# Moving a head's gates and sums into the head ahead of it, and spreading the projection units between the levels

## The edit

`start` is split: `gates` (ACT) and `bounds`, `keys`, `queries` (DVE) of head h+1 run inside the body of head h, in front of its final merge, and `sums` follows that merge. The sigmoid of the output gate moves into `gates` of the next head, and the finish of head h-1 moves behind the operand of level 1 of head h. The decayed queries `QE`, which lay in `lf`, get a home in the space of the step-size tables of the scan stage, now one tensor `tok`. On TensorE the units of the next head stand in turn between the levels: 0 ahead of the diagonal product, 1, 2 and 3 ahead of levels 1, 2 and 3 (the chunk states after 3), 4 ahead of levels 4 and 5, 5 ahead of 6, 6 ahead of the output product, 7 behind it. DVE forms the operands of levels 0 and 1 before it merges the diagonal. `hg_gpsimd` and `hg_sync` are as before. The first head is taken out of DVE's loop.

```diff
@@ -1050,7 +1049,7 @@
         kh = [take(T) for _ in range(2)]
         bh = [take(T) for _ in range(2)]
         qh = take(LAT)
-        QE = [v[:, 0:LAT] for v in lf]
+        QE = [tok[:, LAT * i:LAT * (i + 1)] for i in range(2)]
         Eb = [take(2, LAT) for _ in range(2)]
         KDt = take(2, 5, P)
         Wl = [take(2, LAT) for _ in range(2)]
@@ -1176,22 +1175,27 @@
                 act.wait_ge(s_gmp, 2 * j + b + 1)
                 act.copy((sgm, sgh)[b][j], in_two(bank[b][:, :])).then_inc(s_gc, 1)
 
-            def start(h):
-                act.wait_ge(s_pev, START + 8 * h + 6)
-                act.wait_ge(s_out, START + h)
-                act.wait_ge(s_lw, START + NL * h)
+            def gates(h, before):
+                act.wait_ge(s_pev, START + 8 * h + 5)
                 act.wait_ge(s_b, START + 2 * h)
-                act.wait_ge(s_la, START + (NL + 1) * h)
                 for d in range(2):
                     act.activation(lf[d], pf[d], ACT.Sigmoid)
+                if before is not None:
+                    output_sigmoid(before)
+                act.wait_ge(s_lw, START + NL * h)
+                for d in range(2):
                     act.activation(kh[d], pf[d], ACT.Sigmoid, scale=-1.0).then_inc(s_sg, 1)
                 act.activation(qh, pq, ACT.Sigmoid).then_inc(s_sg, 1)
-                act.activation(sog, pog, ACT.Sigmoid).then_inc(s_sg, 1)
                 act.preload_act_table_set(LOG_EXP)
                 act.wait_ge(s_lbh, h + 1)
-                act.wait_ge(s_sg, 4 * h + 4)
+                act.wait_ge(s_sg, 4 * h + 3)
                 for d in range(2):
                     act.activation(lf[d], lf[d], ACT.Ln, scale=omlh[:, d:d + 1], bias=lbh[:, d:d + 1]).then_inc(s_ln, 1)
+
+            def output_sigmoid(h):
+                act.wait_ge(s_pev, START + 8 * h + 6)
+                act.wait_ge(s_q, h + 1)
+                act.activation(sog, pog, ACT.Sigmoid).then_inc(s_sg, 1)
 
             def end_exps(h, d):
                 act.wait_ge(s_kdd, 2 * h + d + 1)
@@ -1204,50 +1208,66 @@
                 act.wait_ge(s_rsl, h + 1)
                 act.activation(rsd, rsd, ACT.Exp, scale=-0.5).then_inc(s_rsH, 1)
 
+            def level_exp(h, i):
+                act.wait_ge(s_ld, START + NL * h + i + 1)
+                ev = Eb[i % 2].rearrange("p a b -> p (a b)")
+                act.activation(ev, ev, ACT.Exp).then_inc(s_lex, 1)
+
+            def key_copies(h):
+                act.wait_ge(s_kdT, START + h + 1)
+                act.wait_ge(s_kvH, START + h)
+                act.copy(KDt[:, 0, 0:4, :].rearrange("p a b -> p (a b)"), bank[7][:, :])
+                act.copy(KDt[:, 1, 0:4, :].rearrange("p a b -> p (a b)"), bank[6][:, :])
+                act.copy(KDt[:, :, 4, :], bank[5][:, 256:512].rearrange("p (a b) -> p a b", a=2)).then_inc(s_kdc, 1)
+
             def body(h, first, last):
-                start(h)
+                end_exps(h, 0)
+                level_exp(h, 0)
                 if not first:
                     act.wait_ge(s_vc, h)
                     head_unit_copy(act, h, 7)
                     rstd(h - 1)
+                end_exps(h, 1)
+                act.wait_ge(s_out, START + h)
+                for d in range(2):
+                    act.activation(QE[d], bh[d][:, 0:LAT], ACT.Exp).then_inc(s_qee, 1)
+                act.wait_ge(s_chain, START + h)
+                act.activation(etot.rearrange("p a b -> p (a b)"), tot.rearrange("p a b -> p (a b)"), ACT.Exp).then_inc(s_et, 1)
+                level_exp(h, 1)
                 if not last:
                     head_unit_copy(act, h + 1, 0)
-                    head_unit_copy(act, h + 1, 1)
                 else:
                     gate_copy(0, 0)
-                end_exps(h, 0)
-                if last:
                     gate_copy(0, 1)
-                for i in range(NL):
-                    if i == 1:
-                        if not last:
-                            head_unit_copy(act, h + 1, 2)
-                        end_exps(h, 1)
-                        for d in range(2):
-                            act.activation(QE[d], bh[d][:, 0:LAT], ACT.Exp).then_inc(s_qee, 1)
-                        act.wait_ge(s_chain, START + h)
-                        act.activation(etot.rearrange("p a b -> p (a b)"), tot.rearrange("p a b -> p (a b)"), ACT.Exp).then_inc(s_et, 1)
-                    act.wait_ge(s_ld, START + NL * h + i + 1)
-                    ev = Eb[i % 2].rearrange("p a b -> p (a b)")
-                    act.activation(ev, ev, ACT.Exp).then_inc(s_lex, 1)
-                    if i == 1:
-                        act.wait_ge(s_kdT, START + h + 1)
-                        act.wait_ge(s_kvH, START + h)
-                        act.copy(KDt[:, 0, 0:4, :].rearrange("p a b -> p (a b)"), bank[7][:, :])
-                        act.copy(KDt[:, 1, 0:4, :].rearrange("p a b -> p (a b)"), bank[6][:, :])
-                        act.copy(KDt[:, :, 4, :], bank[5][:, 256:512].rearrange("p (a b) -> p a b", a=2)).then_inc(s_kdc, 1)
-                    if last and i in (1, 5):
-                        gate_copy(1, i // 4)
-                    if not last and i in (2, 4, 6):
-                        act.wait_ge(s_q, h + 1)
-                        head_unit_copy(act, h + 1, 2 + i // 2)
+                key_copies(h)
                 if not last:
+                    head_unit_copy(act, h + 1, 1)
+                level_exp(h, 2)
+                if not last:
+                    head_unit_copy(act, h + 1, 2)
+                else:
+                    gate_copy(1, 0)
+                level_exp(h, 3)
+                if not last:
+                    head_unit_copy(act, h + 1, 3)
+                for i in range(4, NL):
+                    level_exp(h, i)
+                if not last:
+                    act.wait_ge(s_q, h + 1)
+                    head_unit_copy(act, h + 1, 4)
+                    gates(h + 1, h)
+                    act.wait_ge(s_q, h + 2)
+                    head_unit_copy(act, h + 1, 5)
                     act.wait_ge(s_vc, h + 1)
                     head_unit_copy(act, h + 1, 6)
+                else:
+                    gate_copy(1, 1)
+                    output_sigmoid(h)
                 act.wait_ge(s_out, START + h + 1)
                 act.wait_ge(s_ohd, START + h)
                 act.activation(sqb, bank[6][:, :], ACT.Square).then_inc(s_sqh, 1)
 
+            gates(0, None)
             body(0, True, False)
             with act.Fori(1, HH - 1) as h:
                 body(h, False, False)
...
                     for d in range(2):
                         mm = pe.matmul(bank[2][:, cs], kh[d][:, cs], qh[:, cs], start=(d == 0), stop=(d == 1))
                 mm.then_inc(s_la, 1)
+                level(h, 0)
+                pe.wait_ge(s_kd, 2 * h + 2)
+                pe.wait_ge(s_ohd, START + h)
+                pe.wait_ge(s_chain, START + h)
+                for d in range(2):
+                    for k in range(5):
+                        ch = ORDER[d][k]
+                        dst = bank[7 - d][:, k * P:(k + 1) * P] if k < 4 else bank[5][:, 256 + d * P:384 + d * P]
+                        mm = pe.transpose(dst, KD[d][:, ch * P:(ch + 1) * P], ident[:, :])
+                mm.then_inc(s_kdT, 1)
+                unit(h, last, 1)
                 if last:
                     early_gate(pe, 1, 0, 0)
-                for i in range(NL):
-                    if i == 1:
-                        pe.wait_ge(s_kd, 2 * h + 2)
-                        pe.wait_ge(s_ohd, START + h)
-                        pe.wait_ge(s_chain, START + h)
-                        for d in range(2):
-                            for k in range(5):
-                                ch = ORDER[d][k]
-                                dst = bank[7 - d][:, k * P:(k + 1) * P] if k < 4 else bank[5][:, 256 + d * P:384 + d * P]
-                                mm = pe.transpose(dst, KD[d][:, ch * P:(ch + 1) * P], ident[:, :])
-                        mm.then_inc(s_kdT, 1)
-                    pe.wait_ge(s_lw, START + NL * h + i + 1)
-                    pe.wait_ge(s_lp, START + (NL + 1) * h + i)
-                    w = Wl[i % 2]
-                    for cc in range(LCH):
-                        mm = pe.matmul(bank[3 - i % 2][:, cc * P:(cc + 1) * P], w[:, 0, cc * P:(cc + 1) * P], w[:, 1, cc * P:(cc + 1) * P],
-                                       start=True, stop=True)
-                    mm.then_inc(s_la, 1)
-                    if i == 3:
-                        pe.wait_ge(s_kdc, h + 1)
-                        pe.wait_ge(s_vc, h + 1)
-                        for d in range(2):
-                            for k in range(5):
-                                dst = bank[(4, 7)[d]][:, k * P:(k + 1) * P] if k < 4 else bank[5][:, d * P:(d + 1) * P]
-                                mm = pe.matmul(dst, KDt[:, d, k, :], Vh[:, ORDER[d][k], :], start=True, stop=True)
-                        mm.then_inc(s_kvH, 1)
```

(152 more changed lines are left out.)

## What the kernel has to compute

```python
qh = silu(q)                                    # per head: key dim 128, value dim 128
log_f = log(lb + (1 - lb) * sigmoid(f))         # one gate for each direction
k = (1 - lb) * sigmoid(-f)
b = cumsum(log_f)                               # inside a chunk
inter = einsum('htk,hkv->htv', q * exp(b), state)
att = einsum('htk,hsk,htsk->hts', q, k, exp(b_t - b_s))     # masked to s <= t
out = inter + einsum('hts,hsv->htv', att, v)
state = exp(b_end) * state + einsum('hsk,hsv->hkv', k * exp(b_end - b), v)
...
oh = rms_norm(o, g_hg_norm) * silu(og)
```

## The kernel as it stood

| what | before |
|---|---|
| median of three runs (lowest to highest) | 2068.09 us (2066.07 to 2069.55) |
| the profiled execution: its time, its span | 2066.07 us, 2064.1 us |
| busy share of the span: PE, DVE, ACT, POOL | 88%, 36%, 22%, 20% |
| mean granted clock of TensorE | 0.944 |
| chain that ended last: PE, DMA, DVE, ACT | 63%, 18%, 8%, 4% |
| first and last level product (L1319) | start at 633.0 us and 1133.0 us |
| idle of PE ahead of L1319, of that put down to DVE's merge (L1430) | 33.3 us, 30.7 us |
| idle of DVE ahead of L1448 put down to ACT's exponent (L1232) | 64.1 us |
| idle of ACT ahead of L1232 put down to POOL's differences (L1161) | 42.4 us |

### Profiler output for the unedited kernel

One profiled execution on the slowest core, in us unless ns is written; L12 is line 12 of the kernel. 1 busy time (PEld: TensorE's weight loads), 2 busy tenths in 40 slices (PEclk: granted clock), 3 DMA queues, 4 the chain that ended last, 5 costly groups with the idle time before them and its releaser, 6 DMA issues.

```text
span 2064.1 us, 18569 instructions
## 1 busy us (share of the span) xinstructions
PE 1810.3 (88%) x7064; PEld 979.6 (47%) x7064; DVE 750.2 (36%) x1148; ACT 445.2 (22%) x713; POOL 413.9 (20%) x464
## 2 busy tenths in 40 slices
PE   6899999999988999999998999999559777888782
PEld 1455555555556667666675444444423333333331
DVE  1524635454456554565557412213311000000003
ACT  2221332415142443243333100002100000000001
POOL 0103222231425532454235000000000000000000
PEclk9999999999999999999999999999669999998997
DMA  7211312213221111111120752503559999999993
GB/s 272 86 60 49 116 55 88 75 48 103 61 62 41 31 41 41 41 41 30 51 81 21 258 170 92 183 0 136 221 241 430 429 429 429 430 429 429 430 404 155
DMA packets 153554, 350.25 MB, mean 170 GB/s; under 512 B 14065, under 2 KB 104394, under 8 KB 140442
## 3 DMA queue, kind: packets, MB, share of 16 engines
q1 hardware_dynamic: 135962, 325.34, 41.4%
q10 hardware_dynamic: 12496, 15.75, 2.2%
q0 software_dynamic: 5040, 8.40, 1.1%
HBM read 346.09 MB, written 13.32 MB: 174 GB/s over the span
## 4 chain that ended last, share of the span: by engine, by line
PE 63%; DMA 18%; DVE 8%; issue 4%; ACT 4%; POOL 2%; SPq 0%; ACTq 0%; POOLq 0%; DVEq 0%
PE bank L710 10%; PE bank L748 5%; PE bank L2130 5%; PE bank L499 5%; DMA arena<-in_w_up_dram 5%; PE bank L1646 5%; DMA arena<-in_w_gate_dram 5%; PE bank L1259 4%; PE bank L1665 3%; PE bank L1648 3%; PE bank L504 3%; PE bank L1319 2%; PE bank L2148 2%; PE bank L495 2%; DMA arena<-acs_dram 2%
## 5 line engine op out<-in xcount | busy, mean ns | idle before, releaser
L710 PE MATMUL bank<-stay,arena 128*128 128x512 f32 (+1 forms) x704 | 243.2, 501 | 9.9 <-DVE arena L935 7.7
L2130 PE MATMUL bank<-arena 128*64 128x512 f32 x832 | 203.7, 647 | 47.7 <-DMA arena<-in_w_up_dram 30.9
L710 PEld LDWEIGHTS bank<-stay,arena 128*128 128x128 f32 x704 | 133.7, 192 | 111.7 <-issue 101.6
L499 PE MATMUL bank<-arena 128*128 128x512 f32 x384 | 168.9, 593 | 1.5 <-ACT stay L611 1.5
L2130 PEld LDWEIGHTS bank<-arena 128*64 128x64 f32 x832 | 71.4, 149 | 178.5 <-issue 176.9
L2192 DVE TENSOR_TENSOR arena<-arena,bank 128x512 f32<-128x512 f32 x17 | 11.7, 688 | 326.0 <-PE bank L2130 326.0
L748 PE MATMUL bank<-arena,stay 128*128 128x512 f32 x256 | 114.0, 595 | 1.4 <-DVE arena L974 1.4
L499 PEld LDWEIGHTS bank<-arena 128*128 128x128 f32 x384 | 72.2, 190 | 85.8 <-issue 85.4
L2045 POOL DMA_INDIRECT y_dram<-arena x17 | 17.2, 1011 | 445.7 <-DVE arena L2199 445.2
L2148 PE MATMUL bank<-arena 128*64 128x512 f32 x384 | 90.1, 624 | 16.5 <-issue 7.8
L1159 POOL TENSOR_TENSOR arena<-arena 128x256 f32<-128x256 f32 x112 | 89.2, 796 | 49.5 <-DVE arena L1449 35.3
(11 more groups left out here) (369 smaller groups left out, 2639.8 us busy)
## 6 DMA issues: line engine op xcount, KB each, us to landing
arena<-in_w_gate_dram SPq DMA_DIRECT2D x26, 2048.0 KB, 26.8
arena<-in_w_up_dram SPq DMA_DIRECT2D x26, 2048.0 KB, 26.0
arena<-in_w_down_dram SPq DMA_DIRECT2D x24, 2048.0 KB, 28.0
arena<-in_w_in_dram SPq DMA_DIRECT2D x58, 512.0 KB, 3.8
arena<-in_w_ada_dram SPq DMA_DIRECT2D x12, 2048.0 KB, 10.9
stay<-in_w_down_dram SPq DMA_DIRECT2D x10, 2048.0 KB, 25.2
stay<-in_w_gate_dram SPq DMA_DIRECT2D x8, 2048.0 KB, 27.0
stay<-in_w_up_dram SPq DMA_DIRECT2D x8, 2048.0 KB, 27.3
```

Source lines behind the costliest of these rows:

```text
L499: mm = pe.matmul(b[:, :], w[:, k, :], src[:, k, 0:LAT], start=(k == 0), stop=(k == KT - 1))
L710: mm = pe.matmul(ps[:, 0:n], w[:, k, :], hT[:, k, o:o + n], start=(k == 0), stop=(k == KT - 1))
L2130: mm = pe.matmul(b[cols, :], xgT[r][:, k, cols], w[u][:, k, :], start=(k == 0), stop=(k == KT - 1))
```

## Timing with the edit

Run time went down by 2.2%.

The changed kernel takes 2021.88 us (median of four runs, 2020.08 to 2024.13) where the kernel before takes 2067.25 us beside it: ratio 0.978, 95% interval 0.9763 to 0.9797, 45 us. The profiled execution took 2020.66 us with a span of 2018.3 us; the mean granted clock rose from 0.944 to 0.955 and TensorE's share of the chain that ended last from 63% to 71%.

A forecast was written before the change was run, and what follows sets the result against it. TensorE was taken to bound the head stage; seven heads at 5.0 us give 35 us and the last head some 8 us, so 43 us reach the end: 2025 us, 8 times in 10 between 2013 and 2046.

The forecast's parts named there:

- A gap ahead of level 1 in every head: Head stage: TensorE idles 3.96 us ahead of level 1 until DVE, whose gates and sums start late, has merged the diagonal.
- a second reason: Between levels 0 and 1 no projection unit stands on TensorE, so nothing there covers the 3.96 us wait.
- A gain of 5.0 us in a middle head: Each of seven heads gains 5.0 us: a gap costing 5.7 us goes, with 0.7 us allowed for a new wait.
- 0.7 us lost because the transposes wait for the finish of the head ahead: Behind level 0, transposes may wait for the previous head's finish, now after level 1's operand on DVE; 0.7 us allowed.
- Seven heads gain alike: All heads but the last, the first included, were counted at the same gain: 7 x 5.0 = 35 us.
- 8 us in the last head: Last head: waits of 3.16 us at level 1 and 3.21 us before its output product go, some 8 us with slow work.
- All of it reaches the end: Stages behind start when the head stage ends, so its whole 43 us gain should shorten the kernel.
- The danger named: Final merge behind next head's keys and queries, with late finish, stops TensorE 8 us a head: 2086 us; slower 0.08.

## Looking back

### Why the prediction was right, and where it missed

The main cause of the 45 us is that ACT and DVE do the gates and sums of a head while TensorE still works on the head ahead: the six middle heads became 40.2 us shorter together, 37.2 us of it by the early start with TensorE's units in their old places. With that early start and the old places the kernel took 2019.5 us, and a period, the time from one head to the next, fell from 66.70 to 60.50 us; with the units spread between the levels and the gates where they were it took 2100.7 us, 35 us more than before; with DVE's products of the queries moved behind the merge alone it took 2064.7 us, no difference that can be measured. The last head gave another 11.3 us, and the first one took 6.8 us back. The forecast of 2025 us against 2021.9 us rested on the early start, and its terms fared differently:

- A gap ahead of level 1 in every head, ended by ACT's and DVE's late chain: right. TensorE now has no idle time in a middle head, where it had a gap of 3.96 us. The forecast gave the missing unit between levels 0 and 1 as a second reason; without a unit there, but with the early start, 0.18 us of the gap stayed.
- A gain of 5.0 us in a middle head, from 5.7 us for what a gap costs (3.96 us of waiting, 1.03 in level 1, 0.75 in the unit behind it) less 0.7 us for a new wait: too small. The period fell by 6.7 us. Of the missing 1.7 us, 0.7 us are the new wait, which did not come. Another 0.5 us lies in unit 3, the first work behind level 1, where the forecast took one head as typical: it took 4.37 us there, but 4.18 to 5.71 us and 4.86 us in the mean over the six heads, against 3.62 us undisturbed. And the transposes ahead of the gap had started some 0.3 us late as well.
- 0.7 us lost because the transposes wait for the finish of the head ahead, which comes later on DVE: not there. The finish ends 0.55 us before TensorE arrives.
- Seven heads gain alike: this step failed. The first head has no head ahead of it, its gates start as late as before, and the change took away two of the three units that covered them. TensorE waited 13.1 us there and the head became 6.8 us longer, where 5.0 us shorter had been forecast; with the units back in their old places it was 4.7 us shorter than that, still 2.1 us longer than in the kernel before.
- 8 us in the last head, with waits of 3.16 us at level 1 and 3.21 us ahead of the output product: too small, 11.3 us measured, and the first place was misread. The 3.16 us stood ahead of level 2; level 1 waited 0.91 us. All three waits went, against a new one of 1.18 us behind the head, and so did what ran slowly behind them: the output product took 2.7 us instead of 5.3 (1136.46 to 1141.72 us before, 1094.38 to 1097.06 after), the gate products behind level 2 3.60 us instead of 5.29. Which part of the change did this was not run alone. The trace points to TensorE's order and not to the early start: in the kernel before, the operand of level 2 came after ACT's copies of the transposed keys, which could start only at 1105.73 us, behind TensorE's transposes, and TensorE had no other work ahead of level 2; now 3.60 us of gate products stand there.
- All of it reaches the end: right. The head stage gave 44.7 us and the span 45.8 us.
- The danger named, that the final merge behind the next head's keys and queries stops TensorE: it did not. The merge ends 5.5 us before the output product's turn.

So that the sum came out within about 3 us is in part luck, as three misses cancel: six heads gave 40.2 us where 30 had been counted, the last gave 3.3 us more than counted, and the first gave 11.8 us less (6.8 lost where 5.0 were to be won).

### What to carry to other kernels

When a head of a loop opens with a long chain over the small engines, see which engine's fixed order lets it start only after the last product of the pass ahead: moving that start earlier made a middle head 6.2 us shorter here even with TensorE's old order, and spreading TensorE's work without it lost 35 us. Count the first and the last pass by themselves; an order that suits the middle passes takes cover away from the first, which has no pass ahead to hide in (6.8 us lost here). Price a gap on TensorE with the work behind it, over several passes and not one.

### What the runs showed of the hardware

A gap costs more than its length, and not the same each time. The windows of the kernel before around one gap of 3.96 us that TensorE (PE) spent waiting ahead of level 1 (start and end, length; busy time of PE, PEld, DVE, ACT and POOL with their instructions; granted clock of TensorE; DMA share; GB/s):

```profile
830.00:836.00 6.00, 5.86 (x39) 4.48 (x37) 5.69 (x7) 3.54 (x7) 6.00 (x6) 1.00 0.00 0
836.30:840.10 3.80, 0.00 (x0) 0.00 (x0) 3.80 (x5) 2.39 (x5) 3.80 (x5) 0.83 0.00 0
840.20:842.00 1.80, 1.80 (x8) 1.80 (x9) 1.78 (x3) 0.00 (x0) 1.80 (x3) 0.50 0.00 0
...
844.00:846.00 2.00, 2.00 (x7) 1.59 (x7) 0.00 (x0) 0.00 (x0) 1.87 (x3) 0.60 0.00 0
846.00:848.00 2.00, 2.00 (x14) 1.84 (x13) 0.00 (x0) 0.54 (x2) 0.00 (x0) 1.00 0.00 0
```

The granted clock is 1.00 up to the gap and falls during it. When TensorE is back at work at 840.2 us it is 0.50, the lower of the two levels (1.2 of 2.4 GHz), and from 846 us on it is 1.00 again, with TensorE busy throughout in between. In this head unit 3, the projection unit behind level 1, took 5.39 us; one head earlier 4.37; in the fifth head 4.22; in the second 5.71, as TensorE's timeline there has it:

```profile
708.27 5.71 PE L495 MATMUL bank<-stay,arena 128*128 128x256 f32 x16
```

Undisturbed it takes 3.62 us. So the same gap of 3.96 us cost some 0.6 to 2.1 us in this unit, beside 1.0 us in the matmuls of level 1 (2.08 us instead of 1.05). The Trainium skill, page TensorE: Matmul & The Clock Gate, section "HAM oscillation — how this bites in real kernels", describes a wait inside a loop that sends the array back to the low clock, so that the cost is "paid 32 times instead of once". The traces agree: the granted clock was 0.50 directly behind the gap in each of the six middle heads, and in a middle head of the kernel after it is 1.00 throughout.
